# Mixture-of-experts rows fetched by indirect DMA instead of one-hot matmuls, with three full expert weight sets on chip

**Profiler page.** The page is one execution under the profiler, slowest core; times in us unless marked ns, Lnnn a source line. Parts: engine busy times, 40 slices in busy tenths (PEclk is TensorE's granted clock), DMA queues, the critical chain, the costliest instruction groups (busy, mean ns, idle before and its releaser), DMA issues.

```text
span 607.9 us, 9917 instructions
## 1 busy us (share of the span) xinstructions
PE 529.1 (87%) x4255; PEld 403.3 (66%) x4255; DVE 227.7 (37%) x450; ACT 138.1 (23%) x214; POOL 77.1 (13%) x95
## 2 busy tenths in 40 slices
PE   1899999999999989983799999999999999999800
PEld 1788999999899789982666655565555445555300
DVE  1523349448943652356611122112211212121137
ACT  7524311124042522255101011011110101011123
POOL 1900000001810000037000000000000000000004
PEclk9899998999899999997799999999999999999965
DMA  9742302222041020049957799947999999999064
GB/s 308 254 161 70 130 10 71 70 70 71 1 139 46 26 69 2 1 167 418 415 229 313 274 356 391 401 181 271 360 378 378 374 406 377 362 369 358 16 236 197
DMA packets 36028, 132.61 MB, mean 218 GB/s; under 512 B 2964, under 2 KB 20120, under 8 KB 23704
## 3 DMA queue, kind: packets, MB, share of 16 engines
q1 hardware_dynamic: 33400, 127.36, 54.7%
q0 software_dynamic: 2304, 4.20, 1.8%
q10 hardware_dynamic: 288, 0.53, 0.2%
HBM read 125.79 MB, written 10.49 MB: 224 GB/s over the span
## 4 chain that ended last, share of the span: by engine, by line
PE 84%; DVE 8%; DMA 2%; ACT 2%; issue 2%; SPq 0%; POOL 0%; DVEq 0%; POOLq 0%; ACTq 0%
PE bank L1165 31%; PE bank L1343 19%; PE bank L1331 16%; PE bank L1363 9%; PE bank L1154 3%; PE bank L1120 2%; PE bank L1269 1%; DVE x_sb L1094 1%; DVE a_fk L1017 1%; DMA x_sb<-x_in 1%; DVE x_sb L1091 1%; DMA er_sb<-expert_rows 1%; PE bank L1151 1%; PE bank L1208 1%; ACT a_fk L655 1%
## 5 line engine op out<-in xcount | busy, mean ns | idle before, releaser
L1165 PE MATMUL bank<-w_hi,hi_T 128*128 128x256 f32 x384 | 111.8, 291 | 1.5 <-DVE lo_T L881 1.5
L1165 PE MATMUL bank<-w_lo,hi_T 128*128 128x256 f32 x384 | 110.0, 286 | 0.0
L1165 PE MATMUL bank<-w_hi,lo_T 128*128 128x256 f32 x384 | 109.9, 286 | 0.0
L1331 PEld LDWEIGHTS bank<-slot_of,h_part 128*128 128x128 bf16 x1536 | 97.7, 147 | 16.0 <-issue 16.0
L1343 PE MATMUL bank<-wgu,a_fk 128*64 128x512 f32 x448 | 99.2, 595 | 8.3 <-DVE a_fk L1017 6.2
L1331 PE MATMUL bank<-slot_of,h_part 128*128 128x128 bf16 x1536 | 99.8, 228 | 3.7 <-DVE slot_of L1005 3.7
L1165 PEld LDWEIGHTS bank<-w_hi,hi_T 128*128 128x128 f32 x384 | 75.1, 196 | 2.0 <-DVE lo_T L881 1.7
L1343 PEld LDWEIGHTS bank<-wgu,a_fk 128*64 128x64 f32 x448 | 33.8, 137 | 63.9 <-issue 61.1
L1165 PEld LDWEIGHTS bank<-w_lo,hi_T 128*128 128x128 f32 x384 | 75.1, 196 | 0.3 <-issue 0.2
L1165 PEld LDWEIGHTS bank<-w_hi,lo_T 128*128 128x128 f32 x384 | 75.0, 195 | 0.0
L736 DVE TENSOR_TENSOR w_lo<-w_raw,w_hi 128x2048 fp32r<-128x2048 f32 x15 | 34.4, 2291 | 35.1 <-ACT w_hi L533 35.1
(11 more groups left out here) (185 smaller groups left out, 596.8 us busy)
## 6 DMA issues: line engine op xcount, KB each, us to landing
wgu<-w_gate_in SPq DMA_DIRECT2D x14, 2048.0 KB, 13.2
wgu<-w_up_in SPq DMA_DIRECT2D x14, 2048.0 KB, 17.7
wd<-w_down_in SPq DMA_DIRECT2D x8, 2048.0 KB, 9.1
a_hT<-w_down_in SPq DMA_DIRECT2D x8, 2048.0 KB, 8.8
w_raw<-w_in_in SPq DMA_DIRECT2D x12, 1024.0 KB, 5.3
w_raw<-w_out_in SPq DMA_DIRECT2D x4, 1024.0 KB, 5.8
wgu_spare<-w_gate_in SPq DMA_DIRECT2D x2, 2048.0 KB, 14.1
wgu_spare<-w_up_in SPq DMA_DIRECT2D x2, 2048.0 KB, 18.6
```

The lines of the kernel that those rows point to most:

```text
L1165: last = pe.matmul(dst, left[a](k), right[b](k), start=(k == 0 and n == 0), stop=(k == KD - 1 and n == 2))
L1331: last = pe.matmul(bank[:, 3 + k // 4, (k % 4) * P:(k % 4 + 1) * P], part[:, t, k:D:KD], slot_of[:, b, t, :], start=(t == 0 and p == 0), s ...
```

**Starting point.**

| quantity | value |
|---|---|
| median of 3 runs | 611.25 us (609.55 to 612.35) |
| span of the profiled execution | 607.9 us |
| PE busy | 529.1 us, 87% |
| DVE, ACT, POOL busy | 227.7, 138.1, 77.1 us |
| mean DMA rate over the span | 218 GB/s |
| moved in all | 132.61 MB |

**Computes.**

```python
def hierarchical_moe(h, w_router_group, w_router_expert, w_gate, w_up, w_down):
    ...
    g_idx = jnp.argmax(p_group, axis=-1)
    ...
    top_vals, top_idx = lax.top_k(in_group, TOP_K_IN_GROUP)
    w_top = p_sel[:, None] * jax.nn.softmax(top_vals, axis=-1)
    e_idx = g_idx[:, None] * EXPERTS_PER_GROUP + top_idx
    combine = jnp.sum(jax.nn.one_hot(e_idx, N_EXPERTS, dtype=jnp.float32) * w_top[..., None], axis=1)
    ...
        hid = jax.nn.silu(jnp.einsum('td,edf->tef', hb, w_gate)) * jnp.einsum('td,edf->tef', hb, w_up)
        return jnp.einsum('tef,efd->td', hid * cb[..., None], w_down)
```

**Change tried.** The one-hot matmuls, their matrices and the three bfloat16 parts of `h2` are gone. ACT stores each tile of `h2` to a DRAM tensor `h2_rows` as soon as it is there. The slot table `tab` (row number 2 x token + choice for each slot and step) gets a sister `gtab`, the same shifted right by one bit, which is the token. GpSimd issues an indirect load of the rows of a step into `xg[b]` (128 partitions x 4 KB, again without the empty slots), and PE transposes it with 8 float32 transposes. The loads of steps 1 and 2 are issued when the table is ready; that of step s + 2 follows when `hgT_done` has reached s, ahead of the store of step s on the same queue.

The on-chip memory is laid out anew, so that three full weight sets fit: `wgu[0..2]` and `wd[0..2]`. Steps 1 to 12 take them in turn and are written out; the last four steps use sets 0 and 1. Gate and up of pair 0 are loaded as soon as `y_ready` is 4 (the input of the output projection is complete), ahead of `w_raw` unit 14 on SP's queue, and down of pair 0 ahead of unit 15.

PE's order within a step is now `gate_up(n)`, `gathered_T(n+1)`, `hidden_T(n)`, `down(n)`.

```diff
     expert_rows = nc.dram_tensor("expert_rows", (2 * T, D), F32, kind="Internal").ap()
+    h2_rows = nc.dram_tensor("h2_rows", (T, D), F32, kind="Internal").ap()
...
+        wgu = [at("wgu0", R3, [P, 2, 2, KD * F]), at("wgu1", R1, [P, 2, 2, KD * F]),
+               at("wgu2", R2, [P, 2, 2, KD * F])]
+        wd1 = sb("wd1", [P, 2, KF * D])
+        wd = [t[:, :, :] for t in (at("wd0", R3 + GU, [P, 2, KF * D]), wd1, at("wd2", R0, [P, 2, KF * D]))]
...
+                if u == UNITS_IN + 2:
+                    sp.wait_ge(y_ready, G)
+                    load_gate_up(sp, 0, 0)
+                if u == UNITS_IN + 3:
+                    load_down(sp, 0, 0)
...
                 if u == 3:
-                    load_down(sp, 0, 0)
+                    load_down(sp, 1, 1)
             sp.wait_ge(wo_done, 4 * NT)
-            load_gate_up(sp, 0, 0)
             load_gate_up(sp, 1, 1)
+            load_gate_up(sp, 2, 2)
             sp.wait_ge(logit_done, NT)
-            load_down(sp, 1, 1)
-            sp.wait_ge(part_ready[2], NT)
-            load_gate_up(sp, SPARE, 2)
+            load_down(sp, 2, 2)
+
+            def next_pair(b, n, pair):
+
+                sp.wait_ge(gu_done, n)
+                load_gate_up(sp, b, pair)
+                sp.wait_ge(down_done, n)
+                load_down(sp, b, pair)
+
+            for s in range(DEEP + 1, FULL + 3):
+                next_pair((s - 1) % DEEP, s - DEEP, s - 1)
             sp.wait_ge(steps_ready, 1)
             n_double = double_steps(sp)
...
+            with sp.Fori(FULL // 2, n_double - 1) as m:
                 for b in range(2):
...
+                    next_pair(b, m * 2 + (b + 1), ((m + 1) % (PAIRS // 2)) * 2 + b)
...
-            for t in range(NT):
-                pool.wait_ge(part_ready[0], t + 1)
-                pool.wait_ge(h2T_done, t + 1)
-                pool.tensor_tensor(h2[:, t, :], h2[:, t, :], h2_part[0][:, t, :], ALU.subtract)\
-                    .then_inc(rest_ready, 1)
...
+            def gather(b, idx, limit):
+                pool.indirect_dma_start(
+                    xg[b], None, h2_rows, bass.IndirectOffsetOnAxis(ap=idx, axis=0),
+                    bounds_check=limit, oob_is_err=False).then_inc(gathered[b], 16)
...
+            pool.wait_ge(h2_stored, 16 * NT)
+            pool.wait_ge(tab_ready, 1)
+            for s in range(1, 3):
+                gather((s - 1) % 2, gtab[:, s - 1:s], T - 1)
...
+            for s in range(1, FULL + 1):
+                pool.wait_ge(hgT_done, s)
+                gather((s - 1) % 2, gtab[:, s + 1:s + 2], T - 1)
+                rows_ready(s)
+                scatter((s - 1) % 2, tab[:, s - 1:s], 2 * T - 1)
...
-            def part(n, t):
-
-                act.wait_ge(rest_ready if n else h2_ready, t + 1)
-                act.activation(h2_part[n][:, t, :], h2[:, t, :], ACT.Copy).then_inc(part_ready[n], 1)
+            def store_h2(t):
+
+                act.wait_ge(h2_ready, t + 1)
+                act.dma_start(h2_rows[t * P:(t + 1) * P, :], h2[:, t, :]).then_inc(h2_stored, 16)
...
+                dve.wait_ge(tab_step, c + 1)
+                dve.tensor_scalar(gtab[:, c * PAIRS:(c + 1) * PAIRS], tab[:, c * PAIRS:(c + 1) * PAIRS], 1, None,
+                                  ALU.logical_shift_right).then_inc(tab_ready, 1)
...
-            slots_filled(0, 1)
             slots_of(0)
...
             last.then_inc(deal_ready, 1)
+            table_of(0)
...
-                for k in range(KD):
-                    for t in range(NT):
-                        for p, part in enumerate(h2_part):
-                            last = pe.matmul(bank[:, 3 + k // 4, (k % 4) * P:(k % 4 + 1) * P], part[:, t, k:D:KD],
-                                             slot_of[:, b, t, :], start=(t == 0 and p == 0),
-                                             stop=(t == NT - 1 and p == 2))
-                last.then_inc(hgT_done, 1)
+                pe.wait_ge(gathered[b], uses)
+                transposes(lambda k: bank[:, 3 + k // 4, (k % 4) * P:(k % 4 + 1) * P],
+                           lambda k: xg[b][:, k:D:KD], KD, hgT_done)
...
+            def step(b, w, n, uses, before, more):
+
+                gate_up(w, n, uses)
+                if more is not None:
+                    gathered_T(1 - b, n + 1, more)
+                hidden_T(n)
+                down(w, n, uses, before)
```

378 lines of the change are left out of this document (142 added, 236 removed).

**Outcome.** Faster: a run takes 5.8% less time than it did.

The changed kernel takes 575.69 us in the median of four runs (572.85 to 577.21). The kernel before took 610.4 us in the same session (609.48 to 612.35). The ratio is 0.942, 95% interval 0.938 to 0.945. The profiled execution of the changed kernel has a span of 573.0 us, 34.9 us less than the span of the earlier trace rows.

What follows compares the result with a forecast made beforehand. The bound moves from PE to the DMA engines: 309.9 (first `gate_up` ends) + 1 (restart) + 13 x 17.0 (pairs) + 9.7 (tail) = 541.6 us at the last `down`, 35.0 less than before; total 576.3 us, 8 in 10 range 562 to 593.

Steps and rivals of the forecast that it cites:

- Part 1: PE's work in an expert step: 12.7 us, 4.9 less than before, with 2.2 us between `gate_up` and `down`.
- Part 2: DMA work in an expert step: weights 14.9 us, store 1.05, gather 1.05; the bound moves to the DMA engines.
- S: DMA time for one pair in the expert steps, weights plus store plus gather: 17.0 us, bounds 16.5 and 18.1.
- the two-set ring: In the old expert steps, refills asked for too late let the queue run dry; its restart lost 1.6 us a step.
- Part 3: Expert steps after the first `gate_up`: 13 pairs still to come, 1 us of restart, 13 S, and a 9.7 us tail.
- T1: The end of the first `gate_up`, put at 309.9 us, bounds 304.3 and 313; 309.2 before the change.
- Part 4: Routing up to T1: first gather issued at 289.4, landing in 8.7 us, then 11.8 us to the end of `gate_up`.
- Part 5: Early load of pair 0 in the output projection costs nothing, hidden by slack of 2 us or more, and 9 us.
- The cheap side: Rival for expert steps and start: S of 16.5, gather in 3.1 us, no clock loss at the end; 562.2 us, chance 0.12.
- the rival with 375: Rival for the expert steps: sustained DMA rate 375, not 423, so 18.2 us per pair; 592 us, chance 0.11.
- The gather as the wait: Rival for the expert steps: gather landing on GpSimd's queue decides from 26 us; at 35 us, 674 us; chance 0.04.
- nothing gained: Rival for the expert steps: gather and store cost 3.7 us a pair more, S is 19.7; 611 us, chance 0.04.

Runs made afterwards that it cites:

- e5_two_sets: The changed kernel with two weight sets instead of three, taken in turn for all 16 steps: 587.05 us, 0.957 of the kernel before.
- e6_gather_first: The changed kernel with gate and up loads of pair 2 held back until the first two row loads have landed: 569.7 us, 0.930 of the kernel before.
- e1_no_gather: The changed kernel with the indirect row loads of steps 3 to 16 given only empty slots, so no rows move: 0.918 of the kernel before.
- e4_late_pair0: The changed kernel with pair 0's weights loaded after the output projection instead of during it: 0.941 of the kernel before.

**Why the prediction was right, point by point.**

**The sum.** Predicted 576 us; measured 575.69. The end of the last `down` was put at 541.6 and is at 538.37 + 3.65 = 542.0. Single terms were off in both directions, and partly cancelled. A hit this close is luck: the same kernel measured 572.70 us in a second session, and its last `down` ended at 538.6.

**Part 1, PE's step.** Predicted 12.7 us with 2.2 between `gate_up` and `down`; measured 12.57 and 2.1. Right.

**Part 2, a pair by DMA.** Predicted S = 17.0 us; measured 17.05 by the spacing, 16.9 by the length less the other terms. The total is right and the inside isn't quite. Weights are 15.04 to 15.12 (14.9 predicted, the rate is 418 to 420 and not 423), store and gather cost 0.87 and 0.78 us by length (1.05 each predicted). The average work of both is that of their bytes (1.20 us a step); the rest is the uneven engines, which the prediction had priced as lost rate. Its sign of being right, a rate of 390 to 410 GB/s, missed for the same reason: it was 418, since the engines that are ahead never wait. So the term was about right for a reason that was only half known. The reason given for the full queue, three sets instead of two, was wrong: `e5_two_sets` shows the share at 1.01 with two. So the 1.6 us that the prediction put down to the two-set ring were not the ring's alone.

**Part 3, pairs left.** 13 pairs after T1 and waits from about step 9: they come from step 8 on (393.89), and the queue is never dry from 316 to 523. The tail was right in size and not in its parts. The last gate and up weights were put at 541.6 - 9.1 - 1.9 - 3.7 = 526.9; they land at 529.4, because of the taper. In exchange the last `gate_up` waits only 0.47 us, keeps its clock and takes 7.09 us, not 9.1. That is +2.5 and -2.0.

**Part 4, T1.** Predicted 309.9; measured 311.2, and 307.8 in the second execution. DVE's small operations did what was said:

```profile
279.17 0.18 DVE L928 TENSOR_TENSOR rt_sb<-rt_sb,first_w 128x16 f32<-128x16 f32 x1
279.58 0.17 DVE L930 TENSOR_TENSOR rt_sb<-rt_sb 128x16 f32<-128x16 f32 x1
279.79 0.50 DVE L933 COPY_PREDICATED rt_sb<-rt_sb 128x32 f32<-128x32 int32 x4
```

Against 1.98, 1.84 and 2.37 us in the earlier trace rows: 5.3 us together, where I said 5.0. The Trainium skill, SBUF — State Buffer, "SBUF: two separate sides", says that an operation of DVE with two inputs in SBUF and one of GpSimd that reads SBUF share a port pair, and that whichever comes second stands still until the other is done. The trace agrees here, and in the tail too (2.88 against 1.28 us, above). The slot matmuls took 1.92 us instead of 1.0, at half clock, and the landing 9.49 instead of 8.7; it was right to price it by a row under load and not by the bytes. `gate_up` took 9.95 instead of 9.1 us: the clock cost 2.9 us and not 2.0. In the second execution it took 8.44 us, so the clock cost 1.4. The Trainium skill, DMA: Bandwidth & Descriptors, "Anatomy of one DMA — SWDGE (gpsimd) path", gives 2.6 us for this landing (an estimate by its formula). The trace has 9.49, and even the short queue of `e6_gather_first` 4.57, so here the measurement decides.

**The clock in the steps.** Predicted 2 us in each waiting step, free of charge. Measured: 2.5 to 2.8 us in every second step in one execution, 1.7 us in seven steps in a row in the other. It is free of charge: both have steps 17.05 us apart and the same length, since what a slow `gate_up` takes longer is taken off the next wait for weights. The length of the wait alone doesn't decide it: in `e1_no_gather` `gate_up` takes 7.09 us after a wait of 2.72 and 8.78 after one of 2.81.

**Part 5, at no cost.** The output projection isn't held up. ACT's split starts where it did in the earlier trace rows:

```profile
241.59 1.92 ACT L539 ACTIVATE w_hi<-w_raw 128x2048 fp32r<-128x2048 f32 x1 [9.60 <-PE bank L1125]
```

**What was over-estimated in the change itself.** The prediction counted three pairs on the chip at T1 as the gain. `e5_two_sets` and `e4_late_pair0` divide it: the third set is worth 9 to 10 us, and the early load of pair 0 nothing that could be measured. The other edits together, in `e5_two_sets` against the kernel before, are worth 25 us (587.05 against 612.31 in the same session), of which the length has 21.8 (245.6 against 267.4). By their place in the trace that is PE's shorter step, under which the DMA engines run without gaps. No run takes the one-hot matmuls and the new order of PE's work apart.

**The rivals.** The cheap side needed a pair in 16.5 us and a landing in 3.1; they were 17.05 and 9.49. The sustained rate is 418 to 420 GB/s, so the rival with 375 is out. The gather as the wait needed a landing of 26 us; the median was 10.6. The clock came back in every step, and "nothing gained" needed S = 19.7. (That is 2.7 us above 17.0; the 3.7 in the prediction is a slip.)

**What to carry to other kernels.**

When a change makes the DMA queue the bound, count what the queue still has to bring after the first use, pairs times the price of a pair, and set it against the point of that first use. An early load is worth only what it takes out of a time in which the queue is busy; here it merely moved an idle stretch. And before a latency-bound indexed load, keep the queue short: holding back 4.2 MB of weights that nobody needed yet was worth 4.9 us of landing in the trace and 1.2% by the ratios (0.930 against 0.942), more than the whole early load of pair 0.
